# A decoder layer on eight cores: earlier loads at the gate phase, MLP rows transposed by DMA

## The edit

In attention the last group's latent units use other buffers, one group fewer has its fills shifted by `LATER`, the second half of the casts is issued one group later with three weight chunks between two casts in place of two, and the rows of the gate phase's second group are loaded together with the first's. In the gate phase VectorE and the weight loads wait for less of attention's end, the first group's first sum is done by VectorE, and MLP unit 0 is scaled and transposed earlier, with two up projections ahead of the last output projection. In the MLP the normed rows are transposed by a DMA issued from SyncE, and the gains are applied in place in SBUF.

```diff
@@ attention: other buffers for the last group's latent units, fills, casts @@
+    aT_last = [at("aTl%d" % i, [128, 2, TG], BF16, 180.25 + 2 * i) for i in range(3)]
+    oc_last = at("ocl", [128, TG], F32, 186.25)
-    LATER = [48, 48, 0, 0]
+    LATER = [48, 0, 0, 0]
+    def aT_of(i):
+        return (aT_last if U[i][:2] == ("mla", NQ - 1) else aT)[i % 3]
+    def oc_of(i):
+        return oc_last if U[i][:2] == ("mla", NQ - 1) else oc
...
-        g1, g3, g6 = WORDER[("uk", 0, 3)], WORDER[("uk", 2, 3)], WORDER[("uk", 5, 3)]
+        g1, g3, g6 = WORDER[("uk", 0, 3)], WORDER[("uk", 2, 3)], WORDER[("uk", 6, 3)]
...
         for i in range(16):
-            load_chunks(order[g6 + 2 * i:g6 + 2 * i + 2])
+            load_chunks(order[g6 + 3 * i:g6 + 3 * i + 3])
             cast(16 + i)
...
                 gates.load(e, 0)
+                gates.load(e, 1)
...
+    def stick_dead(e):
+        e.wait_ge(s_av, first[(NQ - 1, "mla")])
+        e.wait_ge(s_om, nm0[first[(NQ - 1, "mla")]])
+        e.wait_ge(s_ost["sb"][(NQ - 1) % 2], 64 * NQ // 2)
+    def computed(e):
+        e.wait_ge(s_av, NU)
+        e.wait_ge(s_om, nm0[NU])
@@ gate phase @@
-    hT = [at("hTc%d" % i, [128, 8, TG], BF16, 104.25 + 20 * i) for i in range(2)]
+    hT = [at("hTc%d" % i, [128, 8, TG], BF16, 124.25 - 20 * i) for i in range(2)]
... tensor
         for tb in range(4):
-            mlp.between_out_proj(e, tb)
+            mlp.ups_of_out_proj(e, tb)
             out_proj(NQ - 1, tb)
... scalar
                         wait(e, s_mg, 8 * n + eb - 1)
+                        if n == 0 and eb == 1:
+                            attention.computed(e)
...
-                if n == NQ - 1 and eb == 4:
+                if n == NQ - 1 and eb == 1:
+                    e.wait_ge(s_sy, 4 * (n - 1) + 1)
                     mlp.stats(e, 0)
+        mlp.relu(e, 0)
         for tb in range(4):
+            mlp.relu(e, tb + 1)
             y_square(NQ - 1, tb)
-            if tb < 3:
-                mlp.relu(e, tb)
... vector
         def y_norm(n, tb):
+            if n == 0 and tb == 0:
+                e.wait_ge(s_gbc, 16)
...
-        e.wait_ge(s_gbc, 16)
-        attention.finished(e)
...
+                    if n == 0 and br == 1:
+                        e.wait_ge(gb.free[slot], gb.at[("b", 0, eb, 1)][2])
+                        e.tensor_tensor(out=gt[eb % 2][0][:], in0=gt[eb % 2][0][:], in1=g_[:], op=ALU.add).then_inc(s_m0, 1)
                     if n and br == 0 and 1 <= eb < 5:
+                        if n == 1 and eb == 1:
+                            attention.finished(e)
                         y_copy(n - 1, eb - 1)
...
-                    if n == NQ - 1 and br == 2 and eb == 6:
+                    if n == NQ - 1 and br == 2 and eb == 2:
                         mlp.scaled(e, 0)
-        mlp.turned(e, 0)
+                    if n == NQ - 1 and br == 2 and eb == 5:
+                        mlp.turned(e, 0)
+        mlp.square(e, 0)
         for tb in range(4):
+            mlp.square(e, tb + 1)
             y_copy(NQ - 1, tb)
-            if tb:
-                mlp.square(e, tb - 1)
... gpsimd
         for eb in range(8):
             if eb == 4:
-                attention.sums_dead(e)
-                e.dma_start(out=wout[:], in_=d["wout"], max_dma_last_dim=4096).then_inc(s_wout, 16)
-                attention.finished(e)
+                attention.stick_dead(e)
             e.dma_start(out=wb[eb][:], ...)
+        attention.sums_dead(e)
+        e.dma_start(out=wout[:], in_=d["wout"], max_dma_last_dim=4096).then_inc(s_wout, 16)
+        attention.computed(e)
...
                     residual(n - 1, 1)
-                    residual(n - 1, 2)
+                    if n < NQ - 1:
+                        residual(n - 1, 2)
+            if n == NQ - 1:
+                residual(n - 1, 2)
... sync
             if n + 1 < NQ:
-                load(e, n + 1)
+                if n:
+                    load(e, n + 1)
             else:
...
                 mlp.load(e, 0)
                 mlp.load(e, 1)
+                mlp.turn(e, 0)
@@ MLP @@
-    def prep(e, n, half):
-        ...
-                i = e.transpose(out=pst[:, 3, kk * UT + tb * 128: kk * UT + (tb + 1) * 128],
-                                in_=hn[:, tb, k * 128:(k + 1) * 128], identity=c["ident"])
-        i.then_inc(tr.full, 1)
+    def turn(e, n):
+        if n >= 2:
+            e.wait_ge(ub.full, ub_last(n - 2))
+        for tb in range(2):
+            e.wait_ge(s_hn, 2 * n + tb + 1)
+            e.dma_start(out=h2T[n % 2][:, :, tb * 128:(tb + 1) * 128], in_=hn[:, tb, :], transpose=True).then_inc(s_flip, 16)
...
     def up(e, i):
         if f == 0:
-            e.wait_ge(tr.free[0], tr.at[(n, 1)][2])
+            e.wait_ge(s_ht, n + 1)
-        if n + 1 < NU and f == 18:
-            prep(e, n + 1, 0)
-        if n + 1 < NU and f == 21:
-            prep(e, n + 1, 1)
...
-    def between_out_proj(e, tb):
+    def ups_of_out_proj(e, tb):
         if tb == 0:
-            prep(e, 0, 0)
-            prep(e, 0, 1)
-        else:
-            up(e, tb - 1)
+            up(e, 0)
+        up(e, tb + 1)
...
-    def h2T_half(e, n, half):
-        ...
+    def gains(e, n, ks):
+        e.wait_ge(s_flip, 32 * n + 32)
+        for k in ks:
+            i = e.tensor_scalar(out=h2T[n % 2][:, k, :], in0=h2T[n % 2][:, k, :],
+                                scalar1=cols[:, C_GMLP + k:C_GMLP + k + 1], scalar2=None, op0=ALU.mult)
+        if ks[-1] == 7:
+            i.then_inc(s_ht, 1)
... vector
-        for i in range(3, NI):
+        for i in range(5, NI):
-            if i in (8, 9):
-                gates.last_norm(2 * i - 16)
-                gates.last_norm(2 * i - 15)
+            if i in (8, 11, 14, 17):
+                gates.last_norm((i - 8) // 3)
             if n + 1 < NU and f == 15:
                 scaled(e, n + 1)
-            if n + 1 < NU and f == 19:
-                h2T_half(e, n + 1, 0)
-            if n + 1 < NU and f == 22:
-                h2T_half(e, n + 1, 1)
+            if n + 1 < NU and f == 21:
+                gains(e, n + 1, range(4))
+            if n + 1 < NU and f == 23:
+                gains(e, n + 1, range(4, 8))
... sync
             if n + 2 < NU:
                 load(e, n + 2)
+            if n + 1 < NU:
+                turn(e, n + 1)
```

More of the change, by code:

```diff
@@ L513, in values @@
             g = n % NG
-            a = aT[i % 3]
+            a = aT_of(i)
             ks = (n - g + kb // 4) % NSLOT
@@ L680, in last_exp @@
             if kind == "sb":
-                e.activation(out=aT[i % 3][:, :, c0:TG], in_=z, func=AF.Exp)._wait_ge(s_cum, sb0[i] + 1).then_inc(s_a, 1)
+                e.activation(out=aT_of(i)[:, :, c0:TG], in_=z, func=AF.Exp)._wait_ge(s_cum, sb0[i] + 1).then_inc(s_a, 1)
             else:
-                e.activation(out=aT[i % 3][:, :, c0:TG], in_=z, func=AF.Exp,
+                e.activation(out=aT_of(i)[:, :, c0:TG], in_=z, func=AF.Exp,
                              scale=MSCALE if kind == "mem" else ASCALE)._wait_ge(s_z, i + 1).then_inc(s_a, 1)
@@ L924, in output @@
                 wait(e, s_om, nm0[i])
-                e.tensor_copy(out=oc[:], in_=ps[:, 4, :]).then_inc(s_of[0], 1)
+                e.tensor_copy(out=oc_of(i)[:], in_=ps[:, 4, :]).then_inc(s_of[0], 1)
             else:
                 wait(e, s_om, nm0[i])
-                e.tensor_copy(out=oc[0:64, :], in_=ps[0:64, 4, :]).then_inc(s_of[0], 1)
-                e.tensor_copy(out=oc[64:128, :], in_=ps[64:128, 5, :]).then_inc(s_of[0], 1)
+                e.tensor_copy(out=oc_of(i)[0:64, :], in_=ps[0:64, 4, :]).then_inc(s_of[0], 1)
+                e.tensor_copy(out=oc_of(i)[64:128, :], in_=ps[64:128, 5, :]).then_inc(s_of[0], 1)
         def normed(i):
@@ L935, in normed @@
             e.wait_ge(s_nr, nm0[i] + 1)
-            e.tensor_tensor(out=out, in0=oc[:], in1=nrm[:], op=ALU.mult).then_inc(s_om, 1)
+            e.tensor_tensor(out=out, in0=oc_of(i)[:], in1=nrm[:], op=ALU.mult).then_inc(s_om, 1)
         e.memset(cs[0][0:64, :], 1.0).then_inc(s_ones, 1)
@@ L1011, in gpsimd @@
         for i in range(16):
-            load_chunks(order[g6 + 2 * i:g6 + 2 * i + 2])
+            load_chunks(order[g6 + 3 * i:g6 + 3 * i + 3])
             cast(16 + i)
-        load_chunks(order[g6 + 32:])
+        load_chunks(order[g6 + 48:])
     def sync(e, gates):
@@ L1152, in phase_a @@
     a.finished, a.weights_dead, a.bank_free, a.s_cast = finished, weights_dead, bank_free, s_cast
-    a.sums_dead = sums_dead
+    a.sums_dead, a.stick_dead, a.computed = sums_dead, stick_dead, computed
     return a
@@ L1343, in gpsimd @@
                 gts = gt[eb % 2]
-                slot, _, after = gb.at[("b", n, eb, 1)]
-                e.wait_ge(gb.free[slot], after)
-                e.tensor_tensor(out=gts[0][:], in0=gts[0][:], in1=gts[1][:], op=ALU.add).then_inc(s_m0, 1)
+                if n:
+                    slot, _, after = gb.at[("b", n, eb, 1)]
```

(44 more changed lines are left out.)

## What the kernel has to compute

```python
def reference(x, mem, positions, ...):
    h = rms_norm(x, ln_mix_pre)
    proj = jnp.einsum('bsd,de->bse', h, w_in)
    c_q, c_kv, k_r, sb_qkv, q_m, gate_logits = jnp.split(proj, IN_SPLITS, axis=-1)
    ...
    o_mla = causal_softmax_attention(q_full, k_full, v_mla, (MLA_NOPE + MLA_ROPE) ** -0.5)
    o_sb = stick_breaking_attention(sq, sk, sv, SB_DIM ** -0.5)
    o_mem = memory_cross_attention(q_m, mkv[:, :, 0], mkv[:, :, 1], MEM_DIM ** -0.5)

    gates = jax.nn.sigmoid(gate_logits + b_gate).reshape(b, s, N_BRANCH, d)
    merged = sum over i of gates[:, :, i] * jnp.einsum('bsc,cd->bsd', o_i, w_branch_out[i])
    y = jnp.einsum('bsd,de->bse', merged, w_out)
    x = x + rms_norm(y, ln_mix_post)

    h = rms_norm(x, ln_mlp_pre)
    u = jnp.square(jax.nn.relu(jnp.einsum('bsd,df->bsf', h, w_mlp_up)))
    x = x + rms_norm(jnp.einsum('bsf,fd->bsd', u, w_mlp_down), ln_mlp_post)
    return x
```

## The kernel as it stood

| | us |
|---|---|
| timed runs: lowest, median, highest | 3128.3, 3236.8, 3429.0 |
| profiled execution: its own time | 3142.3 |
| profiled execution: span of the slowest core | 3140.8 |
| spans of all cores, lowest to highest | 3103.3 to 3140.8 |
| TensorE (PE) busy | 2846.0 (91%) |
| ScalarE (ACT) busy | 1732.2 (55%) |
| VectorE (DVE) busy | 1256.6 (40%) |
| GpSimd (POOL) busy | 509.8 (16%) |

### One profiled run, no edit

How to read it: one execution, slowest core, us unless ns; L and a number is a source line. 1 busy time by engine, 2 the same in 40 slices (tenths; PEclk the granted TensorE clock), 3 DMA queues, 4 the chain that set the end, 5 groups by cost and what they waited for, 6 DMA issues and landing times.

```text
span 3140.8 us, 49067 instructions; the slowest of 8 cores (3103.3 to 3140.8 us)
## 1 busy us (share of the span) xinstructions
PE 2846.0 (91%) x15856; PEld 1404.6 (45%) x15856; DVE 1256.6 (40%) x2222; ACT 1732.2 (55%) x2634; POOL 509.8 (16%) x488
## 2 busy tenths in 40 slices
PE   5688889799887989989989999999999999999997
PEld 2333333333333333333334444444566666666665
DVE  6545444343345445333323333334333343333432
ACT  2357789999865778989973333333232332333322
POOL 1110011000010101000014444444210010110101
PEclk9899999999998989989999999999999999999999
DMA  8753456142434844213346222225501010010100
GB/s 151 142 103 78 91 80 95 48 81 35 95 71 94 120 92 71 58 21 47 63 102 143 89 93 94 91 95 190 188 28 55 28 55 28 28 55 28 44 25 28
DMA packets 113776, 245.12 MB, mean 78 GB/s; under 512 B 8960, under 2 KB 44928, under 8 KB 111488
## 3 DMA queue, kind: packets, MB, share of 16 engines
q0 software_dynamic: 58560, 107.20, 21.4%
q1 hardware_dynamic: 54976, 134.79, 12.8%
HBM read 276.00 MB, written 73.14 MB: 111 GB/s over the span
## 4 chain that ended last, share of the span: by engine, by line
PE 77%; ACT 6%; issue 5%; DVE 5%; DMA 5%; SPq 0%; POOL 0%; DVEq 0%; POOLq 0%; ACTq 0%
PE ps L1519 14%; PE ps L1551 14%; PE ps L1225 9%; PE ps L370 7%; PE ps L1229 4%; PE ps L550 4%; PE ps L546 4%; PE ps L1210 4%; PE ps L533 3%; PE ps L504 3%; PE ps L497 3%; PE ps L524 2%; DMA t_ef<-x 2%; ACT t_aT L681 2%; PE ps L397 2%
## 5 line engine op out<-in xcount | busy, mean ns | idle before, releaser
L1519 PE MATMUL ps<-t_h2T,t_wup 128*128 128x256 bf16 x4096 | 523.0, 273 | 0.5 <-ACT t_rl L1572 0.5
L1572 ACT ACTIVATE t_rl<-ps 128x256 bf16<-128x256 f32 x512 | 194.8, 384 | 589.8 <-PE ps L1519 572.3
L1551 PE MATMUL ps<-t_wdn,t_uT 128*128 128x512 bf16 x2048 | 517.1, 379 | 0.0
L1519 PEld LDWEIGHTS ps<-t_h2T,t_wup 128*128 128x128 bf16 x4096 | 399.4, 98 | 138.8 <-issue 0.7
L1635 DVE TENSOR_TENSOR t_uT<-t_rl 128x256 bf16<-128x256 bf16 x512 | 213.6, 424 | 571.0 <-ACT t_rl L1572 550.2
L370 PE MATMUL ps<-t_hT,t_wch 128*128 128x512 bf16 (+1 forms) x1408 | 355.1, 386 | 35.1 <-DMA t_wch<-w 9.4
L701 ACT ACTIVATE t_ef<-ps 128x1024 f32<-128x1024 f32 (+2 forms) x320 | 288.7, 902 | 147.3 <-PE ps L497 146.3
L683 ACT ACTIVATE t_aT<-ps 128x1024 bf16<-128x1024 f32 (+1 forms) x352 | 301.1, 908 | 40.3 <-PE ps L504 21.7
L1225 PE MATMUL ps<-t_hTc,t_wg 128*128 128x512 bf16 x1344 | 317.5, 379 | 1.1 <-DMA t_wg<-wg 1.1
L1266 ACT ACTIVATE t_gt<-ps,t_cols 128x512 f32<-128x512 f32 x168 | 115.3, 688 | 361.8 <-PE ps L1225 360.2
L681 ACT ACTIVATE t_aT<-ps 128x1024 bf16<-128x1024 f32 (+2 forms) x320 | 289.1, 904 | 32.4 <-PE ps L550 31.5
(11 more groups left out here) (140 smaller groups left out, 3011.8 us busy)
## 6 DMA issues: line engine op xcount, KB each, us to landing
t_wch<-w POOLq DMA_DIRECT2D x144, 256.0 KB, 4.7
t_rx<-x SPq DMA_DIRECT2D x32, 512.0 KB, 6.9
out<-t_rx SPq DMA_DIRECT2D x32, 512.0 KB, 3.2
t_x<-out SPq DMA_DIRECT2D x16, 1024.0 KB, 5.0
out<-t_x SPq DMA_DIRECT2D x16, 1024.0 KB, 4.1
t_og<-oscr SPq DMA_DIRECT2D x8, 1536.0 KB, 10.3
t_wch<-wlow POOLq DMA_DIRECT2D x40, 256.0 KB, 6.0
t_xs<-x SPq DMA_DIRECT2D x16, 512.0 KB, 9.1
```

What stands on the lines that cost most here:

```text
L1519: m = e.matmul(ps[:, slot, 0:UT], wup[f // 4][:, k, (f % 4) * 128:(f % 4 + 1) * 128], h2T[n % 2][:, k, :], start=k == 0, stop=k == 7)
L1551: m = e.matmul(ps[:, 4 + z, :], uT[j % NU_T][:, tb * 128:(tb + 1) * 128], wdn[f // 4][:, f % 4, half * 512:(half + 1) * 512], start=f == 0 ...
```

## A guess before measuring

The prediction took TensorE to set the time where the change acts. From the profiled 3141 us it took 9 (first join), 8 (second join) and 19 (MLP), giving 3105, then 5 for timed runs: 3100 us, range 3065 to 3145.

## On the chip

The kernel now needs 1.1% less time.

The changed kernel takes 3097.6 us (median of 6 executions, 3094.3 to 3098.1). Its time is 0.9886 of that of the kernel before, 95% interval 0.9865 to 0.9907: faster by 1.1%. The median before, 3183.6 us over six executions, is lifted by three of 3237 to 3429 us, which the comparison leaves out; the other three took 3124 to 3130 us. Between their median, 3128.3 us, and 3097.6 us lie 31 us; the ratio stands for some 36.

What follows compares the result with a forecast made beforehand.

Steps and rivals of the forecast that it cites:

- MLP, 19 us forecast: MLP stretch: 256 TensorE transposes, 19.9 us busy, go with no gap around them to fill; saving 19 us.
- if the turned rows land in time: MLP: condition on the 19 us saving; six of 512 steps, 10.6 us, lie between scaling and gains.
- The forecast's way to a slower kernel: MLP: turn by DMA over 15 us, VectorE waits, TensorE stands 8 us in 15 units; 3220 us; slower 0.08.
- First join: Between attention and gates: gain row and stores leave the wait, weight loads start some 9 us sooner; 9 us saved.
- Second join: Between gates and MLP: first MLP rows prepared earlier, two up projections moved ahead; 8 of 14.2 us idle saved.
- Attention, 0 us forecast, give or take 10: Stick-breaking units: later casts and second-group fills change little, TensorE already nine tenths busy; 0, give or take 10 us.
- The sum: Whole kernel: 3141 less 9, 8 and 19 is 3105 us; 5 us more for timed runs gives 3100.

## Review

### Why the time came out near the forecast though its largest term was wrong

The forecast was 3100 us (3065 to 3145), most likely within 2% of the kernel before; the measured time is 3097.6 us and the ratio 0.9886. The kernel is faster beyond its interval, by 31 us between the compared medians (3128.3 to 3097.6; some 36 by the ratio), and no single part of the change makes most of that. Three causes of like size were measured by undoing them one at a time:

- VectorE's first gate work no longer waits for attention's last store and a gain row. With these two waits put back the kernel took 10.0 us more (3107.6 us), and the gate phase 9.6 of the 13.7 us that it had won.
- TensorE no longer transposes the MLP's rows. With its transposes added again the kernel took 10.3 us more (3107.9 us), and the stretch from first to last down projection 13.1 us more. Of that the changed kernel loses 6.9 us again at the start of the MLP.
- The casts of MLP weights no longer fall into attention's fifth and sixth groups. With the casts alone put back the kernel took 3108.7 us, 11.1 more.

The remainder was not tried alone: some 4 us of the gate phase, 6.5 us between the gates and the first down projection, and the other buffers of attention's last units. The parts were measured on different bases, median core and slowest core, and need not add up.

- **MLP, 19 us forecast; this is the step that failed.** From first to last down projection the gain was 6.5 us (895.4 to 888.9). Two things were wrong. First, the forecast took the 19.9 us of busy time of the 256 transposes as their price. A busy time holds the tail of the pipeline, which the next matmul overlaps: eight transposes are listed as 0.61 us and delay the next matmul by 0.44. The units went from 56.5 to 55.6 us, and adding the transposes again cost 13.1 us, not 19. Second, the condition "if the turned rows land in time" was priced at nothing, and it failed in one unit of sixteen.
- **That one unit.** The forecast's way to a slower kernel had VectorE standing at the gains in 15 units, with 8 us lost in each. It happened once, in unit 0, and not for a slow transpose but because SyncE had older stores and waits to go through first. On the slowest core the rows were ready at 2205.9 us, the DMAs were issued at 2219.7, VectorE stood 11.9 us and TensorE 6.8. Unit 0 took 63.2 us (median core). With the same DMAs issued ahead of the last stores, it took 55.6, and the kernel 3091.0 us.
- **First join, between attention and the gates, 9 us forecast.** The mechanism was right: VectorE's wait for the store and the gain row held the first group. The size was low. The gate phase is 13.7 us shorter on the median core (566.6 to 552.9), and its first group went from 34.2 to 21.3 us. The forecast supposed that the gate weights' own time would remain in the way; after, TensorE runs the 96 matmuls of the first group and the gate matmuls behind them in one piece. It also had no term for the slower matmuls behind the pause, some 2 us with the waits put back (granted clock 0.53 over 5.4 us).
- **Second join, between the gates and the MLP, 8 us forecast.** From the last branch matmul to the first down projection 34.9 us became 28.4, a gain of 6.5 us, near the forecast, but the mechanism was only in part the one named. The forecast named earlier MLP rows and two up projections moved ahead. The profiles show that about half of the gain, 3 us (8 us on the slowest core), lies before the last output projection, where TensorE waits for GpSimd's last merged rows: it waited 3.5 to 4.2 us before, 9.1 on the slowest core, and 2.9 to 3.1 after. GpSimd's third residual sum of 2.3 us, which on the slowest core waited another 5.5 us for its rows, stood ahead of them and now comes behind. No run has this order alone, so the share of each part is not shown.
- **Attention, 0 us forecast, give or take 10.** The range held on the median core (4.4 us earlier), but the slowest core sets the time, and in the two profiles it reaches the gates 16 us earlier (1621.9 to 1605.8). The forecast argued from TensorE being nine tenths busy there; in the profile of before it is busy 1368 of the first 1620 us, 84%. Nor did it look at what the casts do to other transfers. With the casts put back alone a weight chunk took 10.3 us to land in the sixth group where it took 3.9, and that group 166 to 171 us where it took 161 to 163. The fills of the second group, which the change also moved, bring nothing that shows: put back alone, the kernel takes 3093.2 us.
- **The sum and its starting value.** The sum took 36 us off the profiled span of 3141 us, and then 5 more for timed runs. Its MLP term was 12.5 us too large, the first join 5 us too small and attention 4 to 16; the errors cancelled, so the nearness of 3100 to 3097.6 us was in part luck and says little for the reasoning. The start was one profiled execution, whose slowest core was late in attention. Nor did the forecast set its 3100 us against a timed value of before: the median printed there, 3236.8 us, would make it a gain of 4%, far more than the measured 1.1%; the quickest, 3128.3 us, would make it 0.9%.

### What to carry to other kernels

Price an instruction that you take off a full TensorE by the step from its start to the next one's start, not by its busy time. When work moves to a DMA queue whose engine also issues and awaits other transfers, look at what stands ahead of it in that program at the start and the end of a phase, not only in the steady state; there one late transfer stops an engine that works in order. Bulk copies that nobody waits for are not free: place them where the transfers that someone does wait for have slack, and judge them by the slowest core.

### What the runs showed of the hardware

The issue of a transposing DMA holds SyncE far longer than that of a plain one. The changed kernel's line of them, with durations as smallest, median and largest in ns, and its time to landing:

```profile
L1535 SPq DMA_TRANSPOSE t_h2T<-t_hnd x32: 1231/2068/4067, 2117.9 to 2994.0; - x32
...
DMA to landing us min/median/max: 3.2/6.0/8.0
```

The plain ones of the MLP are issued in 0.37 to 0.46 us each, though a plain issue can be held up too: one row load of the gate phase took 13.6 us. A transpose of 256 KB lands 6.0 us after its issue (median), while the 1 MB row load issued just ahead of it lands after 5.6. The Trainium skill, page "Advanced Engine Details and Errata", section "X-Bar Transpose (TRN2)", says that transposing DMAs are as fast as regular ones. These rows do not settle it: a quarter of the bytes take as long, but the row load runs beside them, and the quickest of the 32 landed in 3.2 us, where plain weight chunks of 256 KB, on GpSimd's queue, took 3.9 (median). For the steady state of this kernel it is quick enough: beside the 11.9 us of unit 0, VectorE waited 6.1 us in all for transposed rows on this core (18.0 in total), and units 1 to 14 took 55.6 us each.

Also, a pause of TensorE cost more than its length: after 6.8 us without work the granted clock was 0.53 for 5 us, and groups of four down matmuls took 1.86 and 1.50 us in place of 1.03.
